# Attention values projected with tokens on the partitions, and a new order of the projection tiles

## The chip, the cores and the metric

The kernel runs on one core of a Trainium2 chip. The metric is the device time of one execution in microseconds (us); less is better. Engines: PE is TensorE's matmul, PEld its weight load, DVE is VectorE, ACT is ScalarE, POOL is GpSimd, SP is SyncE, which here only issues loads. SBUF is the on-chip memory, PSUM the banks that TensorE writes.

## The reference, cut to what matters

Two layers over two batches of 256 tokens (512 tokens in all), width 1024. Each layer is a SwiGLU feed-forward part, a mixing part, a second feed-forward part and a norm. The mixing part projects the normed input with one matrix and splits the result into seven kinds of columns, four heads of 128 each:

```python
u = _rmsnorm(h, mix_norm[l])
p = u @ w_in[l]
rq, rk, rv, rg, dq, dk, dv = jnp.split(p, splits, axis=-1)
ret = _retention(rq, rk, rv, rg, ret_decay_logit[l], ret_gn_g[l])
dif = _diff_attn(dq, dk, dv, diff_qn_g[l], diff_kn_g[l], diff_lambda[l], diff_subln_g[l], rel_bias_table, lam_init)
h = h + jnp.concatenate([ret, dif], axis=-1) @ w_out[l]
```

"d" is differential attention: q and k are normed in halves of 64, two softmaxes per head and batch are subtracted (the second scaled by lambda), multiplied with the values dv, and normed. "r" is retention: q and k are rotated, their scores are multiplied with a decay matrix and then with the values rv; the result has its mean over the head's 128 channels taken away, is divided by its deviation, and gated with silu(rg). Since the mean is linear in the values, the kernel takes it from the values (each token's 128 value channels less their mean).

## The kernel before, in words

All matmuls of weights are done in three products: each operand is split in a high part in fp32r (`w_hi`, `hg_hi`, `a_hi`) and a low remainder (`w_lo`, `hg_lo`, `a_lo`), and high x high, high x low and low x high are summed in PSUM. SP loads a weight tile of 512 KB into a buffer of `raw`, ACT makes its high part (line 1093), POOL its low part in two halves (line 585), and TensorE runs `product` (lines 691 to 693): 8 x 3 matmuls with a 128x128 weight block stationary and 512 token columns moving. The output has channels on the partitions and tokens along the free axis.

The mixing part has 28 projection tiles (`TILES`, `PROJ_TILES`), one for each kind and head, in steps t = 0 to 30 (`STEPS`). Each engine has its own queue, written in the same order of steps. In step t TensorE does the product of tile t into bank `proj[t]`, and behind it what the tables `scores_at`, `turn_at`, `mixv_at`, `subln_at`, `ret_scores_at`, `ret_mixv_at` and `ret_var_at` put there:

- `scores_at(n)`: the two score products of softmax item n (head n // 2, batch n % 2), plain fp32 (line 986). DVE adds the bias and takes the maximum in the same step (lines 1882, 1885), ACT the exponential with its sum (line 1453). DVE normalises in the step before `turn_at` (lines 1864 to 1872).
- `turn_at(n)`, three steps later: four transposes of the weights (line 962), copied to `a_t` by ACT; `mixv_at(n)`, one later: the product with the values `v` (line 971).
- `ret_scores_at(h)`, `ret_mixv_at(h)`: retention scores (line 1014), the decay multiplied in by DVE (line 1896), product with `v` (line 1026).
- statistics for the norms (lines 811, 812), all in one bank `stat`: TensorE sums squares with a matrix of ones, ACT takes logarithm and exponential (`factor`, lines 1190, 1193); the logarithm frees the bank for the next statistic (`stat_free`). The squares are made by ACT and split by ACT and POOL (lines 1211, 658).

DVE takes each tile out of PSUM at the beginning of its step (`take_over`): a multiply with `rms` (line 1944), or for rk and rq a rotation of four operations (lines 1925 to 1930). It writes the finished outputs in `mixed` (lines 1838, 1840), after line 1856 for a "d" head, after lines 1904 and 1909 for an "r" head.

A "dv" or "rv" tile arrives with channels on the partitions, but the products with `v` want tokens there. So DVE copies it to `values`, and in the next step TensorE turns it in four pieces of 128x128 into `o_ret`: for dv by transposes (line 1002), for rv by a plain fp32 product with `centre`, the identity less 1/128, which turns and takes the mean away at once (line 1004). ACT copies the result to `v` (line 1433).

In the feed-forward parts most tiles are done in seven products of quarter size, each 4 x 3 matmuls of a 128x128 weight block with 256 token columns (also lines 691 to 693). Their buffers `raw_x`, `w_hi_x` and others share their SBUF space with the mixing part's `s1` to `rg`; so SP waits for the end of the mixing part (`h_ready`) before it loads the second feed-forward part's tiles into `raw_x`. The mixing part's weights use the two buffers of `raw` only.

Of the kernel before, what the change touches and what calls it, by code (L numbers as in the profile page):

```python
# [31 lines left out]
ALU = mybir.AluOpType  # L32
# [22 lines left out]
UT = 8  # L55
# [56 lines left out]
for _turn in range(2):  # L112
    _count = [0] * (2 * RAW)
    for _key, _r in RAW_AT.items():
# [6 lines left out]
TILES = ([("rg", h) for h in range(HEADS)] + [(k, h) for h in range(HEADS) for k in ("dk", "dq", "dv")]  # L121
         + [(k, h) for h in range(HEADS) for k in ("rk", "rq", "rv")])
# [11 lines left out]
def scores_at(n): return 7 + 3 * (n // 2) + n % 2  # L134
# [3 lines left out]
def ret_scores_at(h): return 19 + 3 * h  # L138
# [11 lines left out]
VALUES = [tile for tile in TILES if tile[0] in ("dv", "rv")]  # L150
# [37 lines left out]
def build(nc, x, w_gu, w_dn, w_p, w_o, par, lam_vec, table, one_hot, cossin, rel, ident_in, centre_in, y):  # L188
    with ExitStack() as ctx:
# [15 lines left out]
        raw = sb("raw", [P, RAW * UT * P])  # L205
        w_hi = sb("w_hi", [P, SLOTS, UT, P], F32R)
# [11 lines left out]
        centre = sb("centre", [P, P])  # L218
# [11 lines left out]
        lam = sb("lam", [P, 6])  # L230


        with ExitStack() as ffn_only:
# [3 lines left out]
            raw_x = sb_ffn("raw_x", [P, RAW * UT * P])  # L237
# [28 lines left out]
        values = acc  # L266
# [107 lines left out]
        proj_free = signal("proj_free", PROJ_TILES)  # L374
# [6 lines left out]
        value_done = signal("value_done", len(VALUES))  # L381
        value_free = signal("value_free", len(VALUES))
# [98 lines left out]

        block = ctx.enter_context(nc.Block())
# [3 lines left out]
        def _(sp):  # L486
# [28 lines left out]
            def load_ffn(l, f):  # L515
# [5 lines left out]
                for c, n in enumerate(CHUNKS):  # L521
                    if c == 0 and f == 1:

                        sp.wait_ge(h_ready, at(h_ready, l, len(CHUNKS) * KD + KD))
# [3 lines left out]
                    if f == 0 and c == 0:  # L528
# [8 lines left out]
                        if l == 0:  # L537

                            for dst, src in ((ident[:, :], ident_in), (centre[:, :], centre_in)):
                                sp.dma_start(dst, src).then_inc(const_in, 16)  # L540
# [21 lines left out]
        def _(pool):  # L562
# [97 lines left out]
            def attention(l):  # L660
                for t in range(AHEAD):
                    lo(l, E_ATT + t)
                for t in range(STEPS):
                    if t < PROJ_TILES:
                        lo(l, E_ATT + AHEAD + t)
                        kind, hd = TILES[t]
                        if kind in ("dk", "dq"):
                            lo_square(l, "qk", 2 * hd + (kind == "dq"))
                    if (n := at_step(mixv_at, N_ITEMS, t)) is not None and n % 2:
                        lo_square(l, "sub", n // 2)  # L670
                    if (hd_n := at_step(ret_mixv_at, HEADS, t)) is not None:
                        lo_square(l, "ret", hd_n)
# [14 lines left out]
        def _(pe):  # L687
# [240 lines left out]

            def attention(l):
                pe.wait_ge(const_in, at(const_in, 0, 16 * 2))  # L930
                pe.wait_ge(consts_r, at(consts_r, 0, 2))
                for t in range(STEPS):
# [6 lines left out]
                    elif t < PROJ_TILES:  # L939
                        s = t % SLOTS  # L940
                        pe.wait_ge(lo_done, at(lo_done, l, E_ATT + t + 1))
                        if t >= 3:

                            pe.wait_ge(proj_free, at(proj_free, l, t - 2 if t < 5 else t - 1))
                        last = product(proj[t], s, hg_hi, hg_lo, KD)
# [19 lines left out]
                    if (n := at_step(mixv_at, N_ITEMS, t)) is not None:  # L965
                        hd_n, b = n // 2, n % 2
                        pe.wait_ge(turn_free, at(turn_free, l, n + 1))
                        if b == 0 and hd_n:
                            pe.wait_ge(o_d_ready, at(o_d_ready, l, hd_n))
                        for kt in range(QT):  # L970
# [18 lines left out]
                    if kind in ("dv", "rv"):  # L989


                        use = VALUES.index((kind, hd))
                        pe.wait_ge(proj_free, at(proj_free, l, t))
                        if use:
                            pe.wait_ge(value_free, at(value_free, l, use))
                        if kind == "rv" and hd:

                            pe.wait_ge(o_ret_free, at(o_ret_free, l, hd))
# [7 lines left out]
                        last.then_inc(value_done, 1)  # L1006
# [26 lines left out]
            def out_part(l, outs, ks):  # L1033

                for o in outs:
                    if ks[0] == 0:
                        pe.wait_ge(lo_done, at(lo_done, l, E_OUT + o + 1))

                        if o < 2:
                            pe.wait_ge(proj_free, at(proj_free, l, PROJ_TILES - 1 + o))  # L1040
# [37 lines left out]
        def _(act):  # L1078
# [325 lines left out]

            def attention(l):
                factor(l, stat_index("mix"), rms[:, :], 1.0, rms_ready)
                for t in range(STEPS):
                    kind, hd = TILES[t] if t < PROJ_TILES else (None, 0)
                    if t < PROJ_TILES:
                        act.wait_ge(proj_done, at(proj_done, l, t + 1))  # L1410
                        split(l, E_ATT + AHEAD + t)
                    if kind == "rg":
                        act.wait_ge(proj_free, at(proj_free, l, t + 1))
# [3 lines left out]
                    if kind in ("dk", "dq"):  # L1417
                        i = 2 * hd + (kind == "dq")
                        act.wait_ge(proj_free, at(proj_free, l, t + 1))
# [11 lines left out]
                    if kind in ("dv", "rv"):  # L1431
                        act.wait_ge(value_done, at(value_done, l, VALUES.index((kind, hd)) + 1))
                        act.activation(v[:, :, hd, :], o_ret.rearrange("p (a b) -> p a b", b=P), ACT.Copy)\
                            .then_inc(value_free, 1)
# [64 lines left out]
        def _(dve):  # L1499
# [343 lines left out]
            def attention(l):  # L1843
                dve.wait_ge(rms_ready, at(rms_ready, l, 2))
                dve.wait_ge(bias_in, at(bias_in, 0, 48))
                for t in range(STEPS):
                    if t < PROJ_TILES:
                        take_over(l, t)
                    if t == 1:

                        for i in range(2):
# [60 lines left out]

            def take_over(l, t):
# [4 lines left out]
                if kind in ("rk", "rq"):  # L1918
# [10 lines left out]
                    dve.wait_ge(proj_free, at(proj_free, l, t + 1))  # L1929
# [7 lines left out]
                elif kind == "rg":  # L1937
                    dst = rg[:, hd, :]
                else:
                    if use := VALUES.index((kind, hd)):  # L1940

                        dve.wait_ge(value_done, at(value_done, l, use))
                    dst = values[:, :]
# [107 lines left out]
```

## Time and profile before

| | |
|---|---|
| Median of 3 runs | 1901.95 us (1901.64 to 1902.09) |
| Profiled execution, its own time | 1902.16 us |
| Its span | 1900.3 us |
| PE busy | 1882.2 us, 99% |
| PEld busy | 1677.2 us, 88% |
| DVE / ACT / POOL busy | 1137.4 / 906.3 / 1207.8 us |
| Granted TensorE clock, mean | 0.998 |
| Read from memory | 182.44 MB, 98 GB/s over the span |
| Mixing part, first layer, product of step 0 to the output product | about 362 to 603 us |

A row of a timeline gives the start of an instruction and its duration. Matmuls are pipelined: a printed duration of 0.39 us for a 512-column matmul stands beside a distance of 0.23 us to the next one's start, and it is the distances that sum up to the span. A plain fp32 matmul counts as two instructions (x8 for four).

### The profile page before, as it was taken

The numbers are of one execution on the slowest core, as the hardware profiler recorded it, in microseconds if no ns is written. First come the engines' busy times: TensorE is split into PE (matmuls) and PEld (weight loads), VectorE is DVE, ScalarE is ACT, GpSimd is POOL, SyncE is SP. The second block draws the span as 40 slices with busy tenths as digits, with TensorE's granted clock in tenths as the row PEclk, the third lists the DMA queues.
The fourth block names the chain that finished last, engine by engine and source line by source line (L and its number), as shares of the span: only waits on it lengthen the run. The fifth ranks groups of instructions, "written<-read, shape, count | busy, mean of one in ns | idle before, by whom it ended". The sixth has DMA issues, their size and how long they took to land.

```text
span 1900.3 us, 29706 instructions
## 1 busy us (share of the span) xinstructions
PE 1882.2 (99%) x11550; PEld 1677.2 (88%) x11550; DVE 1137.4 (60%) x1857; ACT 906.3 (48%) x1449; POOL 1207.8 (64%) x814
## 2 busy tenths in 40 slices
PE   9999999999999999999999999999999999999997
PEld 7989989888888989989889898998788889899896
DVE  7727657448745745727676476663586377366273
ACT  7525445456425534524565254444564265255252
POOL 6867767555435867857468586765544277678582
PEclk9999999999999999999999999999999999999999
DMA  4433423232223232323224223223222133323231
GB/s 157 137 100 124 133 84 112 78 100 67 67 67 111 89 112 89 105 97 105 84 101 158 74 104 113 88 89 111 78 68 77 45 111 112 111 90 134 68 109 69
DMA packets 54999, 186.46 MB, mean 98 GB/s; under 512 B 6440, under 2 KB 7976, under 8 KB 54860
## 3 DMA queue, kind: packets, MB, share of 16 engines
q1 hardware_dynamic: 53136, 181.61, 28.9%
q10 hardware_dynamic: 1724, 2.96, 0.4%
q8 instruction: 92, 1.51, 0.3%
q14 instruction: 47, 0.39, 0.1%
HBM read 182.44 MB, written 3.15 MB: 98 GB/s over the span
## 4 chain that ended last, share of the span: by engine, by line
PE 88%; POOL 6%; DVE 2%; ACT 2%; issue 1%; DMA 0%; SPq 0%; DVEq 0%; ACTq 0%; POOLq 0%
PE bank L691 17%; PE bank L693 17%; PE bank L692 17%; PE pair L691 9%; PE pair L693 9%; PE pair L692 9%; POOL w_lo L594 1%; PE pair L986 1%; POOL w_lo_x L613 1%; POOL w_lo L613 1%; PE pair L1014 1%; PE bank L971 1%; PE bank L1026 1%; PE bank L729 1%; PE bank L738 1%
## 5 line engine op out<-in xcount | busy, mean ns | idle before, releaser
L585 POOL TENSOR_TENSOR w_lo<-raw,w_hi 128x512 fp32r<-128x512 f32 (+1 forms) x240 | 315.6, 1340 | 384.9 <-ACT w_hi L1093 384.8
L691 PE MATMUL bank<-hg_hi,w_hi 128*128 128x256 f32 (+1 forms) x1396 | 447.0, 320 | 0.7 <-DVE bank L1575 0.7
L692 PE MATMUL bank<-hg_lo,w_hi 128*128 128x256 f32 (+1 forms) x1396 | 441.3, 316 | 0.0
L693 PE MATMUL bank<-hg_hi,w_lo 128*128 128x256 f32 (+1 forms) x1396 | 441.2, 316 | 0.0
L691 PEld LDWEIGHTS bank<-hg_hi,w_hi 128*128 128x128 f32 x1396 | 264.8, 190 | 22.0 <-issue 5.0
L692 PEld LDWEIGHTS bank<-hg_lo,w_hi 128*128 128x128 f32 x1396 | 265.0, 190 | 18.2 <-issue 1.2
L693 PEld LDWEIGHTS bank<-hg_hi,w_lo 128*128 128x128 f32 x1396 | 265.0, 190 | 17.6
L1093 ACT ACTIVATE w_hi<-raw 128x1024 fp32r<-128x1024 f32 (+1 forms) x120 | 124.2, 1035 | 264.3 <-PE bank L693 126.9
L1542 DVE SCALAR_TENSOR_TENSOR h<-pair,h 128x512 f32<-128x512 f32 x100 | 68.9, 690 | 259.4 <-PE pair L693 259.2
L691 PE MATMUL pair<-a_hi,w_hi 128*128 128x512 f32 x440 | 172.7, 393 | 1.9 <-issue 1.1
L693 PE MATMUL pair<-a_hi,w_lo 128*128 128x512 f32 x440 | 171.7, 390 | 0.0
L692 PE MATMUL pair<-a_lo,w_hi 128*128 128x512 f32 x440 | 171.3, 389 | 0.0
L613 POOL TENSOR_TENSOR w_lo_x<-raw,w_hi_x 128x1024 fp32r<-128x1024 f32 x40 | 96.6, 2415 | 86.4 <-ACT w_hi_x L1119 86.4
L691 PE MATMUL bank<-mix_hi,w_hi_x 128*128 128x256 f32 x480 | 135.9, 283 | 1.9 <-DVE u L1620 1.0
L613 POOL TENSOR_TENSOR w_lo<-raw_x,w_hi 128x1024 fp32r<-128x1024 f32 x40 | 96.5, 2413 | 63.1 <-ACT w_hi L1119 63.1
L691 PE MATMUL bank<-mix_hi,w_hi 128*128 128x256 f32 x480 | 135.3, 282 | 0.5 <-DVE w_lo L1607 0.5
L1160 ACT ACTIVATE bank<-bank 128x512 f32<-128x512 f32 x88 | 51.1, 581 | 176.9 <-DVE bank L1650 176.9
L693 PE MATMUL bank<-mix_hi,w_lo_x 128*128 128x256 f32 x480 | 135.3, 282 | 0.0
L692 PE MATMUL bank<-mix_lo,w_hi 128*128 128x256 f32 x480 | 135.1, 281 | 0.0
L692 PE MATMUL bank<-mix_lo,w_hi_x 128*128 128x256 f32 x480 | 134.9, 281 | 0.0
L693 PE MATMUL bank<-mix_hi,w_lo 128*128 128x256 f32 x480 | 134.5, 280 | 0.0
L594 POOL TENSOR_TENSOR w_lo<-raw_x,w_hi 128x1024 fp32r<-128x1024 f32 x40 | 96.5, 2414 | 17.8 <-ACT w_hi L1110 17.8
(291 smaller groups left out, 4895.5 us busy)
## 6 DMA issues: line engine op xcount, KB each, us to landing
raw<-in_w_gu SPq DMA_DIRECT2D x96, 512.0 KB, 3.7
raw_x<-in_w_gu SPq DMA_DIRECT2D x80, 512.0 KB, 3.9
raw<-in_w_p SPq DMA_DIRECT2D x56, 512.0 KB, 3.5
raw_x<-in_w_dn SPq DMA_DIRECT2D x32, 512.0 KB, 3.8
raw<-in_w_dn SPq DMA_DIRECT2D x32, 512.0 KB, 3.6
raw<-in_w_o SPq DMA_DIRECT2D x16, 512.0 KB, 3.4
raw_x<-in_w_dn SPq DMA_DIRECT2D x16, 384.0 KB, 3.4
raw<-in_w_dn SPq DMA_DIRECT2D x16, 384.0 KB, 3.4
```

The lines of the kernel that those rows point to most:

```text
L585: ins = pool.tensor_tensor(columns(lo_[:, part, :]), source[:, part.start * P:part.stop * P], columns(hi[:, part, :]).bitcast(F32), ALU.su ...
L594: pool.tensor_tensor(columns(lo_), raw_tiles(RAW_AT["t", m, 0], UT), columns(hi).bitcast(F32), ALU.subtract).then_inc(g_lo, 1)
L613: pool.tensor_tensor(columns(lo_).rearrange("p (a b) -> p a b", a=2), both, columns(hi).rearrange("p (a b) -> p a b", a=2).bitcast(F32), A ...
L691: pe.matmul(out, hi[:, 0, :], m_hi, start=first, stop=False)
L692: pe.matmul(out, hi[:, 0, :], m_lo, start=False, stop=False)
L693: return pe.matmul(out, lo_[:, 0, :], m_hi, start=False, stop=last)
L729: pe.matmul(outs[s], w_hi[:, s, k, :], hg_hi[:, k, :], start=k == 0, stop=False)
L738: pe.matmul(outs[s], w_hi[:, s, k, :], hg_lo[:, k, :], start=False, stop=False)
L971: last = pe.matmul(o_diff[:, b * SEQ:(b + 1) * SEQ], v[:, b * QT + kt, hd_n, :], a_t[:, kt, :], start=kt == 0, stop=kt == QT - 1)
L1093: act.activation(columns(hi), raw_tiles(RAW_AT["e", e], TILES_OF[e]), ACT.Copy).then_inc(hi_done, 1)
L1160: act.activation(gated, gated, ACT.Silu).then_inc(silu_done, 1)
L1542: dve.scalar_tensor_tensor(out=h[:, k, :], in0=product, scalar=half, in1=h[:, k, :], op0=ALU.mult, op1=ALU.add).then_inc(h_ready, 1)
```

## The change

- The values are projected with tokens on the partitions: the normed input is stationary (`hg_hi[:, k, tokens]`), the weights of two value tiles are moving (2 x 128 columns). Two value tiles stand side by side in `TILES` as a pair; the first step of the pair does token blocks 0 and 1 for both heads, the second blocks 2 and 3. Both weight tiles must be there for the first, and both slots come free only after the second; their successors are split then, two in one step.
- ACT takes the values out of PSUM straight into `v` (`take_values`), scaled by one factor per token. For rv it also sums each row, and DVE takes the mean away in `centre_values`, in the step after. The factors per token come from the diagonal of `rms`, in two DVE operations in step 1.
- The transposes, the products with `centre`, `values` and the load of `centre` are gone.
- New order of the tiles, and new steps: `scores_at` gives 9, 10, 12, 13, 15, 16, 18, 19 (before 7, 8, 10, 11, 13, 14, 16, 17), `ret_scores_at` 21, 23, 25, 28 (before 19, 22, 25, 28).
- `raw_x` has SBUF of its own; the mixing part's weights use four raw buffers, and SP's wait for `h_ready` is gone.

```diff
-            RAW_AT["e", E_ATT + _e] = _e % 2
+            RAW_AT["e", E_ATT + _e] = _e % (2 * RAW)
...
-TILES = ([("rg", h) for h in range(HEADS)] + [(k, h) for h in range(HEADS) for k in ("dk", "dq", "dv")]
-         + [(k, h) for h in range(HEADS) for k in ("rk", "rq", "rv")])
+TILES = [("rg", h) for h in range(HEADS)]
+for _h in (0, 2):
+    TILES += [("dv", _h), ("dv", _h + 1)] + [(k, h) for h in (_h, _h + 1) for k in ("dk", "dq")]
+TILES += ([("rk", 0), ("rq", 0), ("rv", 0), ("rv", 1)] + [(k, h) for h in (1, 2) for k in ("rk", "rq")]
+          + [("rv", 2), ("rv", 3), ("rk", 3), ("rq", 3)])
+VALUES = [t for t, tile in enumerate(TILES) if tile[0] in ("dv", "rv")]
...
-def scores_at(n): return 7 + 3 * (n // 2) + n % 2
+def scores_at(n): return (9, 10, 12, 13, 15, 16, 18, 19)[n]
...
-def ret_scores_at(h): return 19 + 3 * h
+def ret_scores_at(h): return (21, 23, 25, 28)[h]
...
-                    if c == 0 and f == 1:
-
-                        sp.wait_ge(h_ready, at(h_ready, l, len(CHUNKS) * KD + KD))
...
-                        lo(l, E_ATT + AHEAD + t)
+                        if second_value(t):
+                            lo(l, E_ATT + AHEAD + t - 1)
+                        if not first_value(t):
+                            lo(l, E_ATT + AHEAD + t)
...
+            def value_product(l, t):
+
+                s = t % SLOTS // 2 * 2
+                for tt in (0, 1) if first_value(t) else (2, 3):
+                    out = proj[t][:, (tt % 2) * SEQ:(tt % 2 + 1) * SEQ].rearrange("p (a b) -> p a b", a=2)
+                    tokens = slice(tt * P, (tt + 1) * P)
+                    for k in range(KD):
+                        hi, lo_ = w_hi[:, s:s + 2, k, :], w_lo[:, s:s + 2, k, :]
+                        pe.matmul(out, hg_hi[:, k, tokens], hi, start=k == 0, stop=False)
+                        pe.matmul(out, hg_lo[:, k, tokens], hi, start=False, stop=False)
+                        last = pe.matmul(out, hg_hi[:, k, tokens], lo_, start=False, stop=k == KD - 1)
+                return last
...
-                        pe.wait_ge(lo_done, at(lo_done, l, E_ATT + t + 1))
+                        pe.wait_ge(lo_done, at(lo_done, l, E_ATT + t + 1 + first_value(t)))
...
-                    if kind in ("dv", "rv"):
-
-
-                        use = VALUES.index((kind, hd))
-                        pe.wait_ge(proj_free, at(proj_free, l, t))
-                        if use:
-                            pe.wait_ge(value_free, at(value_free, l, use))
...
-                        for tt in range(T // P):
-                            value = values[:, tt * P:(tt + 1) * P]
-                            if kind == "dv":
-                                last = pe.transpose(o_ret[:, tt * P:(tt + 1) * P], value, ident[:, :])
-                            else:
-                                last = pe.matmul(o_ret[:, tt * P:(tt + 1) * P], value, centre[:, :], start=True,
-                                                 stop=True)
...
-                        pe.wait_ge(value_free, at(value_free, l, VALUES.index(("rv", hd_n)) + 1))
+                        pe.wait_ge(value_centred, at(value_centred, l, hd_n // 2 * 2 + 2))
...
+            def take_values(l, t):
+
+                kind, hd = TILES[t][0], TILES[t - t % 2][1]
...
+                for tt in (0, 1) if first_value(t) else (2, 3):
+                    scale = token_rms[:, tt:tt + 1]
+                    at_ = (tt % 2) * SEQ
+                    if kind == "dv":
+                        ins = act.activation(flat(v[:, tt, hd:hd + 2, :]), proj[t][:, at_:at_ + SEQ], ACT.Copy, scale=scale)
+                    else:
+                        for j in range(2):
+                            i = 2 * (tt % 2) + j
+                            ins = act.activation(v[:, tt, hd + j, :], proj[t][:, at_ + j * P:at_ + (j + 1) * P], ACT.Copy,
+                                                 scale=scale, accum_out=value_sum[:, i:i + 1])
+                ins.then_inc(value_taken, 1)
...
-                        split(l, E_ATT + AHEAD + t)
+                        if second_value(t):
+                            split(l, E_ATT + AHEAD + t - 1)
+                        if not first_value(t):
+                            split(l, E_ATT + AHEAD + t)
+                        if t in VALUES:
+                            take_values(l, t)
...
+                    if t - 1 in VALUES and TILES[t - 1][0] == "rv":
+                        centre_values(l, t - 1)
-                    if t < PROJ_TILES:
+                    if t < PROJ_TILES and t not in VALUES:
                         take_over(l, t)
...
+            def centre_values(l, t):
+
+                hd, tt = TILES[t - t % 2][1], 2 * (t % 2)
+                dve.wait_ge(value_taken, at(value_taken, l, VALUES.index(t) + 1))
...
+                values = v[:, tt:tt + 2, hd:hd + 2, :]
+                dve.scalar_tensor_tensor(out=values, in0=spread, scalar=-1.0 / P, in1=values, op0=ALU.mult, op1=ALU.add)\
+                    .then_inc(value_centred, 1)
```

## Rows read from the trace of the kernel before

**Rows 1.** The page, part 1: busy us, share and instructions.
```profile
PE 1882.2 (99%) x11550; PEld 1677.2 (88%) x11550; DVE 1137.4 (60%) x1857; ACT 906.3 (48%) x1449; POOL 1207.8 (64%) x814
```
**Rows 2.** Waits of PE, first and last of ten: us, times, longest.
```profile
PE bank L1074 <- ACT up L1223: 1.2, 2, 0.6
...
PE bank L760 <- DVE hg_lo L1516: 0.3, 1, 0.3
```
**Rows 3.** The chain that ended last, steps 7, 8 and 11.
```profile
406.01 0.59 PE bank L1002 x4
...
413.59 0.43 PE bank L691
...
433.62 0.86 PE bank L971 x4
```
**Rows 4.** Timeline of PE, T24 (end of product 24) to the start of product 26.
```profile
533.65 0.39 PE L811 MATMUL bank<-a_hi,ones_r 128*128 128x512 f32 x1
...
534.10 0.39 PE L691 MATMUL bank<-hg_hi,w_hi 128*128 128x512 f32 x1
...
539.54 1.05 PE L1004 MATMUL bank<-centre,acc 128*128 128x128 f32 x8
540.43 1.89 PE L1014 MATMUL pair<-rkq 128*128 128x256 f32 x8
541.97 0.58 PE L691 MATMUL bank<-hg_hi,w_hi 128*128 128x512 f32 x1
```
**Rows 5.** Timeline of PE, feed-forward; 96 matmuls start from the first row on.
```profile
640.71 0.28 PE L691 MATMUL bank<-mix_hi,w_hi_x 128*128 128x256 f32 x1
...
652.12 0.28 PE L691 MATMUL bank<-mix_hi,w_hi 128*128 128x256 f32 x1
```
**Rows 6.** Timeline of PE: T5, and transposes with scores in step 13.
```profile
392.98 0.40 PE L811 MATMUL bank<-a_hi,blocks_r 128*128 128x512 f32 x1
...
447.87 0.60 PE L962 MATMUL bank<-ident,s 128*128 128x128 f32 x4
...
449.46 0.66 PE L1002 MATMUL bank<-ident,acc 128*128 128x128 f32 x4
```
**Rows 7.** Timeline of ACT behind T5: split, square, logarithm.
```profile
393.18 1.06 ACT L1093 ACTIVATE w_hi<-raw 128x1024 fp32r<-128x1024 f32 x1 [3.11 <-PE bank L693]
394.14 0.61 ACT L1420 ACTIVATE sq<-dkq 128x512 f32<-128x512 f32 x1
...
395.33 0.67 ACT L1190 ACTIVATE s<-bank,eps 128x512 f32<-128x512 f32 x1
```
**Rows 8.** Timeline of DVE, steps 15 to 17: normalising, gain, rotation, normalising, scores.
```profile
465.20 0.17 DVE L1864 RECIPROCAL den<-den 128x4 f32<-128x4 f32 x1
...
469.95 0.74 DVE L1892 SCALAR_TENSOR_TENSOR dkq<-dkq,lam,s 128x512 f32<-128x512 f32 x1
471.40 0.69 DVE L1925 TENSOR_TENSOR rkq<-bank,cs 128x512 f32<-128x512 f32 x1 [0.71 <-PE bank L693]
...
474.29 0.16 DVE L1864 RECIPROCAL den<-den 128x4 f32<-128x4 f32 x1
...
476.84 1.22 DVE L1882 TENSOR_TENSOR soft<-pair,bias 128x1024 f32<-128x1024 f32 x1
...
479.43 0.69 DVE L1925 TENSOR_TENSOR rkq<-bank,cs 128x512 f32<-128x512 f32 x1
```
**Rows 9.** Timeline of DVE, step 24: first and last of four operations of `ret_var`.
```profile
536.25 0.75 DVE L1904 SCALAR_TENSOR_TENSOR o_r<-bank,pr,s 128x512 f32<-128x512 f32 x1 [1.71 <-ACT s L1193]
...
538.58 0.69 DVE L1840 TENSOR_TENSOR a_lo<-o_r,a_hi 128x512 fp32r<-128x512 f32 x1
```
**Rows 10.** Timeline of POOL: low parts of units 4 and 5, and in step 15.
```profile
373.75 5.96 POOL L585 TENSOR_TENSOR w_lo<-raw,w_hi 128x512 fp32r<-128x512 f32 x4 [5.68 <-ACT w_hi L1093]
...
465.72 2.60 POOL L585 TENSOR_TENSOR w_lo<-raw,w_hi 128x512 fp32r<-128x512 f32 x2 [2.39 <-ACT w_hi L1093]
```
**Rows 11.** Timeline of ACT: a softmax exponential with its sum.
```profile
439.37 0.50 ACT L1453 ACTIVATE soft<-soft,neg_max 128x256 f32<-128x256 f32 x1
```

More of the change, by code:

```diff
@@ L118, with first_value, second_value @@
         _count[_r] += 1
-TILES = ([("rg", h) for h in range(HEADS)] + [(k, h) for h in range(HEADS) for k in ("dk", "dq", "dv")]
-         + [(k, h) for h in range(HEADS) for k in ("rk", "rq", "rv")])
+TILES = [("rg", h) for h in range(HEADS)]
[4 more added lines that the diff above has]
+VALUES = [t for t, tile in enumerate(TILES) if tile[0] in ("dv", "rv")]
+assert all(TILES[t][1] % 2 == t % 2 for t in VALUES)
+def first_value(t):
+    return t in VALUES and t % 2 == 0
+def second_value(t):
+    return t in VALUES and t % 2 == 1
 COLUMN = {"rq": 0, "rk": 4, "rv": 8, "rg": 12, "dq": 16, "dk": 20, "dv": 24}
@@ L149 @@
 PAIRS = []
-VALUES = [tile for tile in TILES if tile[0] in ("dv", "rv")]
 for _t in range(STEPS):
@@ L205, in build @@
         raw = sb("raw", [P, RAW * UT * P])
+        raw_x = sb("raw_x", [P, RAW * UT * P])
         w_hi = sb("w_hi", [P, SLOTS, UT, P], F32R)
@@ L217, in build @@
         ident = sb("ident", [P, P])
-        centre = sb("centre", [P, P])
         ones = sb("ones", [P, P])
@@ L230, in build @@
         lam = sb("lam", [P, 6])
+        token_rms = sb("token_rms", [P, T // P])
+        value_sum = sb("value_sum", [P, 4])
         with ExitStack() as ffn_only:
@@ L380, in build @@
         turn_free = signal("turn_free", N_ITEMS)
-        value_done = signal("value_done", len(VALUES))
-        value_free = signal("value_free", len(VALUES))
+        token_diag = signal("token_diag", 1)
+        token_ready = signal("token_ready", 1)
+        value_taken = signal("value_taken", len(VALUES))
+        value_centred = signal("value_centred", HEADS)
         pair_done = signal("pair_done", len(PAIRS))
@@ L480, in stat_index, with taken @@
             return order.index((which, i))
+        def taken(l, t):
+            if t in VALUES:
+                return value_taken, at(value_taken, l, VALUES.index(t) + 1)
+            return proj_free, at(proj_free, l, sum(i not in VALUES for i in range(t + 1)))
         block = ctx.enter_context(nc.Block())
@@ L537, in load_ffn @@
                         if l == 0:
-                            for dst, src in ((ident[:, :], ident_in), (centre[:, :], centre_in)):
-                                sp.dma_start(dst, src).then_inc(const_in, 16)
+                            sp.dma_start(ident[:, :], ident_in).then_inc(const_in, 16)
                     for k in range(KD):
@@ L940, in attention @@
                         s = t % SLOTS
-                        pe.wait_ge(lo_done, at(lo_done, l, E_ATT + t + 1))
+                        pe.wait_ge(lo_done, at(lo_done, l, E_ATT + t + 1 + first_value(t)))
                         if t >= 3:
-                            pe.wait_ge(proj_free, at(proj_free, l, t - 2 if t < 5 else t - 1))
-                        last = product(proj[t], s, hg_hi, hg_lo, KD)
+                            pe.wait_ge(*taken(l, t - 3 if t < 5 else t - 2))
+                        if t in VALUES:
+                            last = value_product(l, t)
+                        else:
+                            last = product(proj[t], s, hg_hi, hg_lo, KD)
                         last.then_inc(proj_done, 1)
@@ L1403, in layer_functions @@
                         act.activation(decay[:, i, :], decay[:, i, :], ACT.Exp).then_inc(decay_exp, 1)
+            def take_values(l, t):
+                kind, hd = TILES[t][0], TILES[t - t % 2][1]
+                if t == VALUES[0]:
+                    act.wait_ge(token_ready, at(token_ready, l, 1))
+                if kind == "rv":
+                    act.wait_ge(mixv_done, at(mixv_done, l, 2 * hd + 4))
+                    if VALUES.index(t) > HEADS:
+                        act.wait_ge(value_centred, at(value_centred, l, VALUES.index(t) - HEADS))
+                for tt in (0, 1) if first_value(t) else (2, 3):
[3 more added lines that the diff above has]
+                        ins = act.activation(flat(v[:, tt, hd:hd + 2, :]), proj[t][:, at_:at_ + SEQ], ACT.Copy, scale=scale)
+                    else:
+                        for j in range(2):
[3 more added lines that the diff above has]
+                ins.then_inc(value_taken, 1)
             def attention(l):
@@ L1430, in attention @@
                         act.activation(flat(a_t[:, :, :]), turned, ACT.Copy).then_inc(turn_free, 1)
[L1431 to L1434, printed above, removed]
                     if (n := at_step(mixv_at, N_ITEMS, t)) is not None and n % 2:
@@ L1936, in take_over @@
                     dst = diff_kq[hd][:, int(kind == "dq"), :]
-                elif kind == "rg":
+                else:
                     dst = rg[:, hd, :]
[L1939 to L1943, printed above, removed]
                 dve.tensor_tensor(dst, source, rms[:, :], ALU.mult).then_inc(proj_free, 1)
```

36 lines of the change are left out of this document (22 added, 14 removed).

## The prediction

> **What bounds the kernel now.** I read the page first: TensorE is busy for 99% of the span [rows 1], and its own waits are next to nothing: ten rows from 1.2 us down to 0.3 us, together 8 us of 1900 [rows 2]. So the time is the sum of TensorE's work plus whatever new wait it meets; time saved on another engine saves nothing, time lost on one costs only when TensorE comes to wait for it. The profiled execution took 1902.16 us, 1.9 us more than its span and 0.2 us more than the median; I sum against 1902.16 and take 0.2 off. Then I read TensorE's order of instructions through the projections, because what counts is the distance from start to start, not the printed duration (they overlap), and last ACT, DVE and POOL in the same steps, for how long after a product each is ready. T15 below is the end of the product of step 15, and so on; the two layers repeat each other.
>
> **What TensorE is relieved of.** A "dv" tile loses four 128x128 transposes. In the chain they take 0.59 us and the product behind them starts at full pace (0.23 us); where no transposes stand, the first matmul behind the scores takes 0.43 us [rows 3]. That is 0.20 us for going back from plain fp32 to fp32r, and it remains, since scores still stand there. So 0.59 + 0.23 - 0.43 = 0.39 us per tile. An "rv" tile loses four matmuls against `centre`, 0.89 us from their start to that of the next operation [rows 4]. Per layer 4 x 0.39 + 4 x 0.89 = 5.1, both layers 10.2 us. I also count the places where plain fp32 turns back to fp32r: 20 steps' groups before, 19 after, 0.2 us each, another 0.4 us.
>
> **What the new product costs.** A tile now takes 24 matmuls of 512 columns, 5.45 us from the first to what follows it (534.10 to 539.54, [rows 4]). A value tile takes 48 of 256 columns. The feed-forward stage runs this form, each with its own weight load: 96 of them lie between the two rows, 11.41 us, 0.119 us each [rows 5]. 48 x 0.119 = 5.70. So 0.25 us more per tile, 16 tiles, 4.1 us. Not shown is a moving operand in two pieces of 128 columns, which is what `w_hi[:, s:s + 2, k, :]` is. Lower bound 0.119; upper bound 0.193, the pace of a plain fp32 pass of 256 columns (eight in 1.54 us, [rows 4]). I take 0.119, since type and column count are those of rows 5.
>
> A page speaks against this form. TensorE: Matmul & The Clock Gate, of the Trainium skill, under "What overlaps and what doesn't", lets a weight load overlap a running matmul only when the row group differs, and under "LDWEIGHTS" it prices a load of 128 columns at 107 ns; by that the 384 added loads would cost 41 us. In rows 5 full-height loads and matmuls together keep 0.119 us, so this trace doesn't bear it out.
>
> TensorE's work alone: -10.2 - 0.4 + 4.1 = -6.5 us.
>
> **New waits.** I walked through steps 2 to 30 in queue order with durations of the trace. Three places come out late.
>
> *Step 15.* Tile 14 is now "dk" 3, so its statistic and the sub-norm's for head 0 fall in one step; before, the tile ahead of each sub-norm statistic was a "dv". Both use bank `stat`, and the second waits for ACT's logarithm of the first. TensorE gets there at 0.45 (statistic) + 1.59 (transposes and scores) = T15 + 2.0 [rows 6]. ACT starts 0.2 after a product, then splits a weight tile, squares, copies, and only then takes the logarithm: its end in the same kind of step is 396.00 (395.33 + 0.67) against 392.98, T15 + 3.0 [rows 6, 7]. Wait: 0.9 us.
>
> *Step 18.* `turn` 4 needs the normalised softmax that DVE makes in step 17. There DVE now has a rotation ("rq" 0) before it, where a plain multiply stood, and the step is short (0.86 + 5.7 = 6.6 us). At T16 DVE does a rotation 2.9, output d0 about 2.8 (estimated from the four operations of rows 9, 3.0), scores 2.5 and a gain 0.7 [rows 8]: with the 0.2 of its start 9.1 us, while the step lasts 0.45 + 1.59 + 0.86 + 0.2 + 5.45 = 8.5 [rows 3, 4, 6]. It enters step 17 0.6 late, rotates to 3.5 and normalises in 2.5 us, or 4.75 where POOL works beside it [rows 8]. End T17 + 6.0 to 8.2 against 6.6. POOL has the low halves of a weight tile (2.6) and of a square (half of that by its size) in that step [rows 10], late because ACT is, so I take 7.3: wait 0.7, bounds 0 and 1.6. Step 20 has the same pattern; there DVE is on time, 0.2 + 2.9 + (2.5 to 4.75) against 6.3 at step 21: wait 0, upper bound 1.5.
>
> *Step 26.* `ret_mixv` of head 2 needs `value_centred` 4. DVE centres tile 25 only at the start of its step 26, behind all of step 25, which holds the retention output of head 1. That output starts on DVE at T + 2.6 now (536.25 against 533.65, [rows 4, 9]) and takes 3.0. In the new step 25 ACT first does a second weight split (1.0, from 393.18 to 394.14, [rows 7]) and four scaled copies with sums. The nearest row takes 0.50 us for 256 columns [rows 11]; for 128 between half and all of it, four are 1.0 to 2.0, I take 1.5. So 2.6 + 1.0 + 1.5 + 3.0 = 8.1, and the centring, one pass of 128x512, 0.7 more (1.8 if POOL slows it): T25 + 8.8. TensorE is there at 1.54 (scores) + 0.65 (statistic with the 0.2) + 5.45 = 7.6. Wait: 1.2 us, bounds 0.7 and 2.8.
>
> Together 2.8 us per layer, 5.6 us; bounds 1.6 and 7.4 per layer.
>
> **Edits that I cost at nothing.** Weight pairs: splits of t + 4 and t + 5 move behind the second value tile, two steps (11 us) ahead of need; ACT needs 1.0 each, POOL 2.6 each. Value tile 4 wants unit 5 already at its start, about 382.1 (T5 at 392.98 less two products, [rows 4, 6]); POOL is done with both at 379.7 [rows 10], 2.4 us of cover. Four raw buffers instead of two let loads run earlier, and the dropped `h_ready` wait frees SP at the second feed-forward part; ACT's waits for data there are no wait of TensorE's [rows 2], so no gain. What is queued behind SP's loads is only further loads. Token factors: two DVE passes in step 1, hidden behind the products of steps 2 and 3; if that cover were gone, twice 0.7 us. Values move from DVE (0.7) to ACT (about 0.8 or 1.5) with a step between. `centre` and the smaller scratch: one 64 KB load less among idle queues. Rotation 27 ends at T27 + 3.1 against scores at T27 + 4.7.
>
> **Sum.** 1902.16 - 6.5 + 5.6 = 1901.3; against the median 1901.1, that is -0.05%. A measurement of this kernel tells about 0.2%, 3.8 us, from no change.
>
> **Rivals.**
> 1. The waits don't come: ACT's sums are short and DVE meets POOL little; step 15 alone or half of it stays. 1902.0 - 6.5 + (0 to 2.4) = 1895.5 to 1897.9, say 1896.6. For it: the lower bounds above, and a kernel in which such steps wait for nothing now. Against: the order at step 15 is fixed by the queue.
> 2. More waits: DVE slowed throughout steps 16 to 21 and 26, near the upper bounds, 5 to 7 us per layer: 1902.0 - 6.5 + 10 = 1905.5, up to 1910. For it: DVE's slow form appears beside POOL. Against: POOL idles in value steps 18 and 24.
> 3. On the other side: the moving operand in two pieces is read at the plain fp32 pace, 768 x (0.193 - 0.119) = 57 us more, 1958. It decides from small amounts: the 0.9 us between forecast and median are gone at 0.0011 us per matmul, and at 0.0061 us (pace above 0.125) the kernel is slower by 0.2%. For it: no row has this form. Against: same type, same columns.
> 4. The weight loads show: 384 loads at 0.145 us (1677.2 / 11550, [rows 1]) are 56 us, 1957. Against: rows 5. The skill's rule above (TensorE: Matmul & The Clock Gate) would be this rival, with its own figure.
> 5. The relief doesn't arrive or more arrives than counted, by some 2 us either way, from fp32 turns that I miscount.
>
> **Numbers.** Forecast 0.47 (1899 to 1903), rival 1 0.24, rival 2 0.15, rival 3 0.06, rival 4 0.02, rival 5 0.06. Faster: rival 1, 0.02 of the forecast and 0.03 of rival 5: 0.29. Slower: 0.06 of rival 2 (it straddles 1905.8), rivals 3 and 4, 0.01 and 0.01 of forecast and rival 5: 0.16. Same: 0.55. The range 1896.2 to 1905.6 holds rival 1 nearly whole, the forecast, and the nearer part of rival 2.
>
> **What would show it.** TensorE: 48 value matmuls at 0.119 us; no 128x128 matmuls with `ident` or `centre` on values; about 11840 matmuls (11550 + 384 - 96). Its waits: a statistic behind `stat` released by ACT's logarithm, four softmax transposes released by DVE, and `o_ret` released by DVE's centring, each twice. Wrong if those waits are missing or stand elsewhere, if ACT's sums run off 0.25 to 0.5 us each, or if the matmul pace isn't 0.119.

## The result, and the profile after

The changed kernel takes 1909.13 us (median of 7 runs, 1907.13 to 1909.89), the kernel before 1901.98 us (7 runs beside them). The ratio is 1.0037, 95% interval 1.0027 to 1.0047: slower, by 7 us, or 0.4%. The forecast was no change, 1901.1 us, with 1905.6 as the upper end.

The profiled execution's span grew by 7.0 us, from 1900.3 to 1907.3. Page, part 1, to be held against [rows 1]:

```profile
PE 1880.5 (99%) x11838; PEld 1688.4 (89%) x11838; DVE 1130.9 (59%) x1853; ACT 915.5 (48%) x1513; POOL 1203.1 (63%) x814
```

11838 matmuls are the 11550 + 384 - 96 of the prediction. TensorE is busy for 1.7 us less in a span that is 7 us longer: it waits. The waits of PE (us in total, times, longest), to be held against [rows 2]:

```profile
PE bank L996 <- DVE s L1924: 3.9, 2, 2.0
PE bank L830 <- ACT s L1209: 2.1, 2, 1.0
PE bank L1045 <- issue: 2.0, 2, 1.0
...
PE bank L996 <- DVE soft L1924: 0.5, 2, 0.3
```

Four waits are new, each once per layer: the transposes of step 18 (line 996) for DVE's normalising, the second statistic of step 15 (line 830) for ACT's logarithm, the retention product of step 26 (line 1045) for the centring (the row names no engine, only "issue"; the run e2_centre_early tests it), and the transposes of step 21. The first three stand where the prediction put them; the fourth it had at nothing, with an upper bound. These figures are idle time after the modelled end of a matmul; from start to start the waits are longer, and that is how they are counted from here on.

The value product keeps its pace. Timeline of PE, first layer, from the first matmul of product 19 to what follows it:

```profile
489.57 0.28 PE L956 MATMUL bank<-w_hi,hg_hi 128*128 128x256 f32 x1
...
495.32 0.60 PE L996 MATMUL bank<-ident,s 128*128 128x128 f32 x4
```

48 matmuls in 5.75 us are 0.120 us each, against 0.119 in [rows 5]; two pieces of 128 columns cost nothing that shows.

Step 15, PE: the statistic waits for the logarithm (line 1209) of the one before, which uses the same bank.

```profile
459.39 0.39 PE L830 MATMUL bank<-a_hi,blocks_r 128*128 128x512 f32 x1
...
460.38 1.13 PE L1021 MATMUL pair<-rkq 64*128 64x256 f32 x8
462.55 0.47 PE L830 MATMUL bank<-a_hi,ones_r 128*128 128x512 f32 x1 [1.03 <-ACT s L1209]
```

From the scores to this statistic it is 2.17 us, where 1.06 is normal: a wait of 1.1 us.

Step 18 is the large one. Timeline of DVE from step 16 on: rotation (lines 1987 to 1992), output of head 0 (line 1908), scores (1934), rotation, normalising (1916 to 1924).

```profile
468.73 0.69 DVE L1987 TENSOR_TENSOR rkq<-bank,cs 128x512 f32<-128x512 f32 x1 [0.40 <-PE bank L712]
...
470.86 1.78 DVE L1992 TENSOR_TENSOR rkq<-rkq,s 128x512 f32<-128x512 f32 x1
472.56 1.77 DVE L1908 SCALAR_TENSOR_TENSOR o_d<-o_d,lam,sub_f 128x512 f32<-128x512 f32 x1
...
475.44 1.22 DVE L1934 TENSOR_TENSOR s<-pair,bias 128x1024 f32<-128x1024 f32 x1
...
478.49 0.68 DVE L1987 TENSOR_TENSOR rkq<-bank,cs 128x512 f32<-128x512 f32 x1
...
481.43 2.49 DVE L1919 TENSOR_SCALAR s<-s,den,lam 128x256 f32<-128x256 f32 x2
483.96 1.76 DVE L1924 SCALAR_TENSOR_TENSOR s<-s,den 128x256 f32<-128x256 f32 x2
```

POOL at the same time:

```profile
470.81 2.98 POOL L601 TENSOR_TENSOR w_lo<-raw,w_hi 128x512 fp32r<-128x512 f32 x2 [5.81 <-ACT w_hi L1112]
481.06 2.71 POOL L601 TENSOR_TENSOR w_lo<-raw,w_hi 128x512 fp32r<-128x512 f32 x2 [7.27 <-ACT w_hi L1112]
483.73 1.31 POOL L674 TENSOR_TENSOR a_lo<-s,a_hi 128x512 fp32r<-128x512 f32 x1
```

And TensorE in the same place:

```profile
477.03 1.03 PE L1006 MATMUL bank<-a_t,v 128*128 128x256 f32 x4
...
483.52 0.28 PE L958 MATMUL bank<-w_lo,hg_hi 128*128 128x256 f32 x1
485.77 1.09 PE L996 MATMUL bank<-ident,s 128*128 128x128 f32 x4 [1.98 <-DVE s L1924]
486.79 2.08 PE L1021 MATMUL pair<-dkq 64*128 64x256 f32 x8
```

Product 17 ends at 477.03; DVE enters step 17 at 478.49, 1.5 us late, and is done with normalising at 485.7. The last matmul of product 18 starts at 483.52, what follows it only at 485.77: 2.25 us apart instead of 0.12, a wait of 2.1 us. Then something is seen that no term of the prediction had: the transposes take 1.02 us from start to start (0.53 elsewhere), the scores 2.01 (1.06 elsewhere). The granted clock of that stretch, in both layers (span in us, then busy us and instructions of PE, PEld, DVE, ACT, POOL, the clock, DMA):

```profile
485.70:489.40 3.70, 3.62 (x14) 2.43 (x15) 2.21 (x7) 0.60 (x1) 0.00 (x0) 0.54 0.16 64
1427.70:1431.40 3.70, 3.63 (x14) 2.38 (x15) 2.28 (x7) 0.60 (x1) 0.00 (x0) 0.54 0.15 61
```

After 2 us without work TensorE's clock goes to 1.2 GHz in place of 2.4: it is 0.50 in every half microsecond from 486.0 to 489.0, and 1.00 again when product 19 starts at 489.57. In this kernel that turns a wait of 2.1 us into a loss of 3.7. TensorE: Matmul & The Clock Gate, of the Trainium skill, has this under "HAM oscillation": idle gaps between bursts of matmuls throw the clock back to half. The trace agrees in that; the page's example has waits of 3 to 5 us, and here 2.25 us from start to start was enough.

Step 26, DVE and then PE: the centring (line 1972) comes after the retention output (1956 to 1882), TensorE's product right after it.

```profile
548.47 0.75 DVE L1956 SCALAR_TENSOR_TENSOR o_r<-bank,pr,s 128x512 f32<-128x512 f32 x1 [1.79 <-ACT s L1212]
...
550.96 0.69 DVE L1882 TENSOR_TENSOR a_lo<-o_r,a_hi 128x512 fp32r<-128x512 f32 x1
551.56 0.68 DVE L1972 SCALAR_TENSOR_TENSOR v<-value_sum,v 128x512 f32<-128x512 f32 x1
```

```profile
545.72 0.40 PE L710 MATMUL bank<-hg_hi,w_hi 128*128 128x512 f32 x1
...
552.35 1.97 PE L1045 MATMUL bank<-s,v 128*128 128x256 f32 x8 [0.99 <-issue]
```

6.63 us for a product that takes 5.45: 1.2 us.

From one landmark to the next (the first matmul of the mixing part and that of the feed-forward part behind it, line 748: 359.6 and 607.6 now, 359.4 and 603.6 before) the mixing part of the first layer is 3.7 us longer, that of the second 3.8 us. That is more than the 7.0 us of the span; the rest of the kernel is 0.6 us shorter.

### The profile page after: what moved, and what is told of

It is laid out like the page before. It is cut to its first block, busy times and chain, and to the rows that moved or that the text cites. A ratio compares the mean times of both kernels' runs of the same rounds, so it can differ in the third digit from the quotient of the medians.

```text
span 1907.3 us, 30323 instructions
## 1 busy us (share of the span) xinstructions
PE 1880.5 (99%) x11838; PEld 1688.4 (89%) x11838; DVE 1130.9 (59%) x1853; ACT 915.5 (48%) x1513; POOL 1203.1 (63%) x814
## 4 chain that ended last, share of the span: by engine, by line
PE 82%; POOL 7%; DVE 5%; ACT 3%; issue 2%; DMA 1%; SPq 0%; DVEq 0%; ACTq 0%; POOLq 0%
PE bank L710 15%; PE bank L712 15%; PE bank L711 15%; PE pair L710 9%; PE pair L712 8%; PE pair L711 8%; POOL w_lo L610 2%; PE bank L956 1%; PE bank L958 1%; PE bank L957 1%; POOL w_lo L629 1%; PE bank L1045 1%; PE pair L1031 1%; PE bank L748 1%; PE bank L757 1%
## 5 line engine op out<-in xcount | busy, mean ns | idle before, releaser
L710 PE MATMUL bank<-hg_hi,w_hi 128*128 128x256 f32 (+1 forms) x1268 | 395.7, 312 | 0.7 <-DVE bank L1617 0.7
L601 POOL TENSOR_TENSOR w_lo<-raw,w_hi 128x512 fp32r<-128x512 f32 (+1 forms) x168 | 215.4, 1309 | 283.5 <-ACT w_hi L1112 283.5
L712 PE MATMUL bank<-hg_hi,w_lo 128*128 128x256 f32 (+1 forms) x1268 | 391.2, 309 | 0.0
L711 PE MATMUL bank<-hg_lo,w_hi 128*128 128x256 f32 (+1 forms) x1268 | 391.2, 308 | 0.0
L710 PEld LDWEIGHTS bank<-hg_hi,w_hi 128*128 128x128 f32 x1268 | 240.8, 190 | 17.1 <-issue 4.9
L711 PEld LDWEIGHTS bank<-hg_lo,w_hi 128*128 128x128 f32 x1268 | 240.9, 190 | 13.2 <-issue 1.2
L712 PEld LDWEIGHTS bank<-hg_hi,w_lo 128*128 128x128 f32 x1268 | 241.0, 190 | 12.4
L601 POOL TENSOR_TENSOR w_lo<-raw_x,w_hi 128x512 fp32r<-128x512 f32 (+1 forms) x120 | 153.5, 1303 | 101.6 <-ACT w_hi L1112 101.6
L1112 ACT ACTIVATE w_hi<-raw 128x1024 fp32r<-128x1024 f32 (+1 forms) x84 | 85.6, 1024 | 167.2 <-PE pair L712 98.0
L629 POOL TENSOR_TENSOR w_lo<-raw_x,w_hi 128x1024 fp32r<-128x1024 f32 x40 | 96.5, 2412 | 63.0 <-ACT w_hi L1138 63.0
```

The source lines that it names most:

```text
L601: ins = pool.tensor_tensor(columns(lo_[:, part, :]), source[:, part.start * P:part.stop * P], columns(hi[:, part, :]).bitcast(F32), ALU.su ...
L629: pool.tensor_tensor(columns(lo_).rearrange("p (a b) -> p a b", a=2), both, columns(hi).rearrange("p (a b) -> p a b", a=2).bitcast(F32), A ...
L710: pe.matmul(out, hi[:, 0, :], m_hi, start=first, stop=False)
L711: pe.matmul(out, hi[:, 0, :], m_lo, start=False, stop=False)
L712: return pe.matmul(out, lo_[:, 0, :], m_hi, start=False, stop=last)
L1112: act.activation(columns(hi), raw_tiles(RAW_AT["e", e], TILES_OF[e]), ACT.Copy).then_inc(hi_done, 1)
```

## The experiments

Theory W: TensorE's work did fall as computed, and the loss is the four late deliveries, each of which goes if its cause goes. Rivals: K, DVE has too much to do in steps 15 to 21 as a whole, so that a wait removed comes back elsewhere; F, the new form of the value product is what costs.

### The normalising ahead of the rotation (e1_norm_first)

```diff
+NORM_FIRST = (17, 20, 21)
...
+                    if t in NORM_FIRST:
+                        normalise_at(l, t + 1)
                     if t < PROJ_TILES and t not in VALUES:
                         take_over(l, t)
```

> Only the order on DVE changes: in steps 17, 20 and 21 the softmax is normalised ahead of the rotation. Theory W (the time is lost in single late deliveries): in step 17 the normalising can start as soon as DVE is free instead of 2.7 us later, so the transposes of step 18 find it ready, TensorE does not idle and its clock does not fall: 3.8 us per layer back, and 0.5 us at step 21. 1909.1 - 8.6 = 1900.5 us. Rival K (DVE has too much work in steps 15 to 21 as a whole): the rotation is now late instead, TensorE waits for a bank or for the scores at steps 18 to 21, and the time stays above 1905 us.

Measured: 1900.77 us, ratio to before 0.9995 (0.9986 to 1.0004). Another order in DVE's queue in three steps returns 8.4 us of 1909.1, where W said 8.6, and K falls. The profiled execution took longer than the median (1903.01 us, with the clock at 0.68 from 10 to 15 us, long before the mixing part); its two mixing parts take 243.8 us each, against 247.9 and 248.0, which is 8.3 us less. In the DVE timeline of this kernel the normalising of step 17 takes 1.8 us instead of 4.5; POOL, shown behind it, isn't at work yet:

```profile
480.55 0.17 DVE L1963 RECIPROCAL den<-den 128x4 f32<-128x4 f32 x1
480.75 0.74 DVE L1966 TENSOR_SCALAR s<-s,den,lam 128x256 f32<-128x256 f32 x2
481.52 0.88 DVE L1971 SCALAR_TENSOR_TENSOR s<-s,den 128x256 f32<-128x256 f32 x2
482.32 0.68 DVE L1998 TENSOR_TENSOR rkq<-bank,cs 128x512 f32<-128x512 f32 x1
```

```profile
483.11 2.55 POOL L602 TENSOR_TENSOR w_lo<-raw,w_hi 128x512 fp32r<-128x512 f32 x2 [7.27 <-ACT w_hi L1113]
```

Now it is the rotation's last step that meets POOL (1.76 us), and nobody waits for it. The granted clock of the stretch is 1.00 and the transposes wait no more.

### The centring ahead of the retention output (e2_centre_early)

```diff
-                    if t - 1 in VALUES and TILES[t - 1][0] == "rv":
-                        centre_values(l, t - 1)
...
+                    if t in VALUES and TILES[t][0] == "rv":
+                        centre_values(l, t)
                     if (hd_n := at_step(ret_var_at, HEADS, t)) is not None:
```

> Only the order on DVE changes: values are centred at the end of their own step, ahead of the retention output, instead of in the next step. Theory W: the wait of step 26 (1.2 us per layer) goes, the others stay: 1909.1 - 2.4 = 1906.7 us. Rival (the retention output of step 25 is itself what is late): no change, 1909 us.

Measured: 1904.42 us, ratio 1.0011 (1.0002 to 1.0020). The wait of line 1045 is gone from the list, so the rival falls, but 4.7 us came back and not 2.4. Most of the other 2.3 us is the clock. The wait of step 18 is as long as before, yet the clock behind it is a different one in each layer:

```profile
485.40:489.10 3.70, 3.68 (x27) 3.05 (x28) 3.55 (x7) 1.83 (x3) 0.00 (x0) 1.00 0.20 80
1424.70:1428.40 3.70, 3.68 (x16) 2.57 (x17) 2.96 (x7) 0.78 (x2) 0.00 (x0) 0.64 0.19 76
```

In the first layer it doesn't fall at all (the transposes and scores take their normal 0.6 and 1.1 us). In the second it falls about 1 us later, at the scores, and then holds down the first matmuls of product 19 as well:

```profile
1427.98 0.41 PE L956 MATMUL bank<-w_hi,hg_hi 128*128 128x256 f32 x1
...
1429.04 0.32 PE L958 MATMUL bank<-w_lo,hg_hi 128*128 128x256 f32 x1
1429.20 0.28 PE L956 MATMUL bank<-w_hi,hg_hi 128*128 128x256 f32 x1
```

The window above ends too early to show that, and the cost is no smaller for it: from the start of product 18 to that of product 20 it is 20.02 us there, 20.07 and 20.06 in the two layers of the changed kernel, and 18.47 in this kernel's first layer. So one fall of two is gone, 1.6 us of the 2.3; the rest is not accounted for. The runs spread from 1903.05 to 1907.23, but so does the kernel before without this wait (1901.60 to 1905.23), so the spread doesn't show the clock.

### The statistic of step 15 in another bank (e3_stat_bank)

```diff
+                bank_ = o_ret if (which, i) == ("sub", 0) else stat
+                if (which, i) != ("sub", 0):
+                    pe.wait_ge(stat_free, at(stat_free, l, stat_index(which, i)))
-                pe.matmul(stat, weights[:, :], hi, start=True, stop=False)
+                pe.matmul(bank_, weights[:, :], hi, start=True, stop=False)
...
-                ins = act.activation(out, stat, ACT.Ln, bias=eps[:, 0:1], scale=scale)
+                source = o_ret if index == stat_index("sub", 0) else stat
+                ins = act.activation(out, source, ACT.Ln, bias=eps[:, 0:1], scale=scale)
```

> The sub-norm's statistic of head 0 goes to the idle bank of o_ret, so that it does not wait for the logarithm of the other statistic in step 15. The wait of 1.1 us at step 15 goes. Theory W with backlog: TensorE reaches step 16 earlier by 1 us, DVE does not, so the wait of step 18 grows by as much: 1909 us, at most 0.5 us either way. Rival (waits are independent and add up): 1909.1 - 2.0 = 1907.1 us.

Measured: 1907.08 us, ratio 1.0025 (1.0015 to 1.0034). Its wait is gone from the list, and the wait of step 18 did grow, but by half, from 3.9 to 4.9 us for both layers:

```profile
PE bank L998 <- DVE s L1927: 4.9, 2, 2.4
PE bank L1047 <- issue: 2.0, 2, 1.0
```

The expected 1909 us missed by 2. The number is that of the rival, 1907.1, but its mechanism isn't: the waits aren't independent, since of the 2.2 us taken away 1.0 came back as a longer wait. That its number is met is chance, and the clock has a part in it: behind the longer wait it is 0.50 in the first layer and 1.00 in the second.

```profile
484.70:488.70 4.00, 4.00 (x14) 2.72 (x15) 2.48 (x6) 0.60 (x1) 0.00 (x0) 0.50 0.15 60
1427.30:1431.30 4.00, 4.00 (x29) 3.37 (x30) 3.85 (x7) 1.92 (x3) 0.00 (x0) 1.00 0.14 53
```

In the first layer it stays down into product 19:

```profile
488.70:491.00 2.30, 2.30 (x12) 2.23 (x11) 2.27 (x4) 1.94 (x5) 0.00 (x0) 0.50 0.00 0
```

From the start of product 18 to that of product 20 this layer takes 21.78 us, the second 18.95, so this one fall costs 2.8 us. The two falls of the changed kernel cost 1.6 each (20.07 against the 18.51 of e5, below). The first layer's mixing part is thus 0.6 us longer than in the changed kernel, the second's 2.3 us shorter; the clock gives back only 0.3 us in all, and some 0.4 us of the difference in span lie outside the mixing parts.

### All three edits (e4_all_three)

> The three edits of e1, e2 and e3 together. Theory W: all four new waits go and what is left is TensorE's work, 2.9 us less per layer than before the change: 1902.0 - 5.8 = 1896.2 us, faster than the kernel before by 0.3%. Rival F (the new form of the value product is what costs): the waits go but the time stays at 1902 us or above. Rival K (DVE's total): between 1899 and 1905 us with waits at steps 18 to 21.

Measured: 1896.83 us, ratio to before 0.9973 (0.9964 to 0.9983): faster than both kernels, and 0.6 us from what was expected. F falls here. Of the four waits none is left; a wait for POOL's low half of a square, 0.5 us per layer, is new:

```profile
PE bank L833 <- POOL a_lo L675: 1.0, 2, 0.5
```

### TensorE kept at work during the wait (e5_filler)

Nobody reads the result of the nine added matmuls.

```diff
+                    if t == 18:
+                        for _i in range(9):
+                            pe.matmul(o_ret, ones_r[:, :], hg_hi[:, 0, :], start=True, stop=True)
```

> The changed kernel with nine idle matmuls of 512 columns (2.05 us at 0.227 us) ahead of the transposes of step 18, where TensorE otherwise idles for 2.3 us. The wait for DVE stays. If the idle stretch costs a second time, through TensorE's clock that falls to its lower level behind it (1.5 us in either layer of the changed kernel's profile), the filler gives that back: 1909.1 - 3.0 = 1906.1 us, the granted clock is 1.0 behind the wait and the spread over runs shrinks. Rival: the slow stretch is absorbed by the next wait or the clock falls all the same: 1909 us.

Measured: 1906.75 us, ratio 1.0023 (1.0014 to 1.0032). The nine matmuls take 2.13 us, the transposes still come when DVE is done, and yet the kernel is 2.4 us faster than the changed one. The clock behind the wait, both layers:

```profile
485.70:489.40 3.70, 3.70 (x29) 3.07 (x28) 3.58 (x6) 1.92 (x3) 0.00 (x0) 1.00 0.11 43
1427.70:1431.40 3.70, 3.70 (x30) 3.26 (x27) 3.61 (x5) 2.03 (x4) 0.00 (x0) 1.00 0.01 4
```

So the fallen clock costs 2.4 us of the 7 by itself, by the medians; by the profiled executions, in which it falls in both layers of the changed kernel, the two mixing parts are 3.2 us shorter. The 3.0 expected took both layers of one profile for the rule; e2 and e3 show that it isn't. The spread is not clearly smaller: eight of eleven runs lie between 1906.33 and 1906.99, but one reaches 1909.12.

### The buffers alone (e6_raw_only)

The kernel before with `RAW_AT` over four buffers, `raw_x` in space of its own, the `h_ready` wait of SP gone and the smaller scratch.

> The kernel before with only the part on buffers: raw_x has its own space, the mixing part's weights use four raw buffers, SP's wait for h_ready is gone, smaller DMA scratch. Theory W: no wait of TensorE hangs on these loads, 1902.0 us, within 0.1%. Rival: earlier loads collide with other traffic or speed the start of a feed-forward part: 1 to 3 us either way.

Measured: 1901.95 us, ratio 0.9998 (0.9989 to 1.0007). No effect, as both expected and predicted.

### The transposes of items 4 and 5 one step later (e7_turn_later)

```diff
-def turn_at(n): return scores_at(n) + 3
+def turn_at(n): return (12, 13, 15, 16, 19, 20, 21, 22)[n]
```

> The changed kernel with the transposes of softmax items 4 and 5 one step later (turn_at 19, 20 instead of 18, 19), so the normalising of item 4 falls in step 18, where DVE has no tile to take. Theory W (DVE is late in step 17 and nowhere else for long): the wait of step 18 and its slow clock go, 1909.1 - 2 x 3.8 = 1901.5 us, if the output of head 2, one step later, is still in time; with a new wait of about 1 us per layer at step 24, 1903.5. Rival K (DVE's total work in steps 15 to 21): the wait only moves, 1907 us or more.

Measured: 1902.75 us, ratio 1.0002 (0.9993 to 1.0011), between W's two numbers; 6.4 us back by a different way than e1. The waits of lines 830 and 1045 are still there, those of the transposes are gone from the list, and the clock is 1.00 from 485 to 490 us and from 1424 to 1429. K would have had the wait move along.

### The value tiles by the old product (e9_old_product)

```diff
-                            last = value_product(l, t)
+                            last = product(proj[t], s, hg_hi, hg_lo, KD)
```

> The kernel of e4 with the product of 24 matmuls of 512 columns for the value tiles, too, in place of 48 of 256 with the tokens stationary. It leaves out the change of orientation, so the values are not those of the reference; instructions of the other engines are the same. It measures what the form costs: 16 tiles x (5.75 - 5.45) = 4.8 us less than e4, 1892.0 us. If the form were free: 1896.8; if its weight loads cost more than the start-to-start distances show: under 1890.

Measured: 1893.35 us, ratio 0.9950 (0.9935 to 0.9966), 3.5 us under e4 by the medians, 4.4 by the ratios, and 1.3 us above what was expected. Its wait for POOL is 0.5 us longer in total, and in the profiled executions its two mixing parts are 5.0 us shorter than those of e4. The form costs 3.5 to 5 us, near the 4.8 that the distances give (16 x 0.30).

### One of four turning matmuls (e8_one_turn)

```diff
-                        for tt in range(T // P):
+                        for tt in range(1):
```

> The kernel before, with one of the four 128x128 matmuls that turn a value tile and the other three left out, so three quarters of the values are not written and the outputs are not those of the reference. It measures the relief alone: three quarters of 0.39 us per dv tile and 0.89 us per rv tile, 0.75 x 10.2 = 7.7 us, 1902.0 - 7.7 = 1894.3 us, if no wait takes their place. Rival: less TensorE work lets a wait of the late engines show, as in the changed kernel: above 1896 us.

Measured: 1894.3 us, ratio 0.9957 (0.9941 to 0.9974), just as computed. With the old order of tiles no wait takes the place of the work. The relief is real: three quarters of it arrive, 7.7 us, or 8.1 against the kernel before in its own runs (1902.39).

## Why the prediction was wrong

- **The relief, 10.6 us.** Right: e8 returns three quarters of its main part, 10.2, to within 0.5 us. The 0.4 us for turns from fp32 is in no run by itself.
- **The value product, +4.1 us.** Near: 5.75 us per tile, 4.8 us by the distances, 3.5 to 5 by e9. Rivals 3 and 4 (the operand in two pieces, the weight loads) didn't come.
- **Step 15, 0.9 us.** Right place and releaser; 1.1 us. Not independent of step 18, though: half of it returns there (e3).
- **Step 26, 1.2 us.** Right: 1.2 us. The four copies with sums take 1.4 us for the 1.5 taken.
- **Step 18, 0.7 us, bounds 0 to 1.6: this step failed.** The mechanism was the one named, rotation and normalising in a short step with DVE late, but the term came out at 3.7 us per layer, for two reasons. First, the wait itself is 2.1 us. I let DVE enter step 17 0.6 us late; it was 1.5. The rotation of step 16 was given 2.9 us by a row where its last operation takes 0.8; it took 1.8 beside POOL, and the normalising ran slow too (to T17 + 8.7, over the upper bound of 8.2). As I read the timelines, ACT is later in its queue than before, so POOL's low half falls on DVE's operations between two SBUF tiles. Second, a bound from row durations at full clock is no bound where the engine idles for 2 us: 1.6 us more per layer where the clock falls as here, 2.4 us in all by e5.
- **Step 20, 0 us, upper bound 1.5.** 0.5 us at the transposes of step 21: also at nothing in the sum, but inside its bound.
- **The buffers and the rest at nothing.** Right (e6).

Per layer the waits are 1.1 + 3.7 + 0.5 + 1.2 = 6.5 us instead of 2.8, both layers 13.0 instead of 5.6. With the work (-10.6 + 4.8 = -5.8) that is +7.2 us; measured +7.15. That they meet so closely is partly luck: the terms belong to the mixing parts, which grew by 7.5 us while the rest shrank by 0.6. The forecast case had nearly the right list of waits, with one of them wrongly sized. By its number the result lies in rival 2 ("more waits", 5 to 7 us per layer, up to 1910 us), which I gave 0.15; by its mechanism only in part, since the excess is at one step and not throughout steps 16 to 21 and 26, and 2.4 to 3.2 us of it are the clock, which no rival had. The upper bounds of the waits, which add up to 6.8 us per layer (0.9 + 1.6 + 1.5 + 2.8) and not to the 7.4 written, would have held the measured 6.5; the range, which stops in the nearer part of rival 2, did not. Nothing here says that the change is bad: with DVE's queue in another order and one statistic in another bank (e4) it is worth 5 us.

What stays open is why the clock falls behind one wait of 2 us and not behind an equal one, and why it stays down for longer in one place. How much of the wait at step 18 is owed to POOL is read off the timelines and not shown: no run took POOL away by itself, and not every operation beside POOL is slow. Not tried was a value product with all four heads moving, 512 columns with tokens stationary, which would keep 24 matmuls per tile; by e9 I estimate it at some 4 us more.

## What to carry to other kernels

On a bound engine price the waits that a new order brings as carefully as the work that it saves; where a late engine has two jobs in a step, ask which of them the bound engine wants first, and put that one ahead in the queue (here 8.4 us for a new order in three steps). Where a walk ends in a wait of about 2 us, add what a fallen clock may cost behind it (here 0 to 2.8 us each time). And let a range take in all late steps at their upper bounds together, since lateness can be handed on: e3 shows it from step 15 to step 18, and the timelines read as if it went from DVE's scores over ACT and POOL back to DVE.

## What the runs showed of the hardware

- Behind a TensorE gap of 2.2 to 2.7 us from start to start the granted clock went to its lower level in four of six cases, and not at all in two (1.00), all in the same place of the program. Two falls of the changed kernel cost 1.6 us each; one that came 1 us later (e2, second layer) as much; the one that stayed down longest (e3, first layer, until 491.0) 2.8 us. Nine matmuls in the gap kept the clock at 1.00 both times.
- DVE operations with all operands in SBUF can stretch while POOL computes: two scalings of 128x256 from 0.74 to 2.49 us, two multiply-adds from 0.88 to 2.83, the rotation's sum from 0.69 to 1.78. All that stretched had POOL beside them, but not all beside POOL stretched: the rotation's sum at 505.68 us took 0.85 us with POOL at work from 504.69 to 507.68. The rotation's first three operations, which read PSUM, took 0.69 either way.
- A moving fp32r operand in two pieces of 128 columns runs at 0.120 us per 256 columns, as one piece does.
